# End of an expert stage: scatter products in six banks, VectorE adds whole rows and scales three of four, TensorE turns the normed rows row by row

**Trace summary.** The page is one execution under the profiler, slowest core; times in us unless marked ns, Lnnn a source line. Parts: engine busy times, 40 slices in busy tenths (PEclk is TensorE's granted clock), DMA queues, the critical chain, the costliest instruction groups (busy, mean ns, idle before and its releaser), DMA issues.

```text
span 1730.9 us, 21297 instructions
## 1 busy us (share of the span) xinstructions
PE 1606.9 (93%) x8997; PEld 828.1 (48%) x8997; DVE 634.1 (37%) x1078; ACT 445.7 (26%) x984; POOL 199.1 (12%) x131
## 2 busy tenths in 40 slices
PE   7999899999989978899999999898999998899787
PEld 4464534343233323488865688754344432333233
DVE  3564411120210215789971456533111212012047
ACT  3232401110101104422135665542111010111043
POOL 2302000000000004353404321000000000000022
PEclk9999999999999999999999999999999999999999
DMA  7007499999999995012120000273899999999941
GB/s 256 0 1 291 177 407 429 427 427 428 428 424 427 428 423 179 0 50 98 65 81 1 2 2 2 99 315 147 335 427 425 429 427 428 423 428 428 426 168 49
DMA packets 50909, 450.34 MB, mean 260 GB/s; under 512 B 4931, under 2 KB 7199, under 8 KB 25599
## 3 DMA queue, kind: packets, MB, share of 16 engines
q1 hardware_dynamic: 50288, 448.67, 62.6%
q0 software_dynamic: 288, 0.22, 0.0%
q10 hardware_dynamic: 239, 0.09, 0.0%
HBM read 446.87 MB, written 2.10 MB: 259 GB/s over the span
## 4 chain that ended last, share of the span: by engine, by line
PE 64%; DMA 16%; DVE 11%; ACT 6%; issue 3%; DVEq 0%; ACTq 0%
PE banks L2029 27%; PE banks L1410 10%; DMA ring<-in_moe_w_down 7%; DMA ring<-in_moe_w_up 6%; DVE misc L2439 4%; PE banks L1660 4%; DMA ring<-in_moe_w_gate 4%; PE banks L1918 3%; PE banks L2006 3%; PE banks L1566 2%; PE banks L1625 2%; PE banks L2057 2%; PE banks L2085 2%; PE banks L1493 1%; DVE misc L2437 1%
## 5 line engine op out<-in xcount | busy, mean ns | idle before, releaser
L2029 PE MATMUL banks<-ring,misc 128*64 128x512 f32 x2048 | 459.3, 599 | 29.4 <-DMA ring<-in_moe_w_up 19.5
L2029 PEld LDWEIGHTS banks<-ring,misc 128*64 128x64 f32 x2048 | 143.8, 138 | 315.8 <-issue 277.2
L2029 PE MATMUL banks<-ring,hid_t 128*64 128x512 f32 x976 | 217.6, 595 | 15.4 <-DMA ring<-in_moe_w_down 12.8
L2805 DVE TENSOR_TENSOR work<-work,banks 128x512 f32<-128x512 f32 x32 | 33.7, 1052 | 465.7 <-PE banks L2029 465.7
L1347 ACT ACTIVATE misc<-banks 32x512 f32<-32x512 f32 x64 | 37.5, 586 | 456.5 <-PE banks L2029 456.1
L2029 PEld LDWEIGHTS banks<-ring,hid_t 128*64 128x64 f32 x976 | 68.4, 137 | 154.8 <-issue 138.1
L746 POOL TENSOR_TENSOR ring<-ring 128x2048 f32<-128x2048 f32 x2 | 10.9, 5456 | 1114.0 <-DVE ring L2853 1114.0
L2820 DVE COPY misc<-banks 32x512 f32<-32x512 f32 x64 | 44.2, 691 | 225.2 <-PE banks L2029 224.8
L1410 PE MATMUL banks<-ring,xt 128*128 128x512 f32 (+1 forms) x296 | 124.9, 581 | 0.2
L2439 DVE SCALAR_TENSOR_TENSOR misc<-ring,conv_w,misc 128x512 f32<-128x512 f32 x96 | 93.9, 978 | 3.4
L1410 PEld LDWEIGHTS banks<-ring,xt 128*128 128x128 f32 x296 | 56.0, 190 | 66.2 <-issue 65.5
(11 more groups left out here) (363 smaller groups left out, 1893.7 us busy)
## 6 DMA issues: line engine op xcount, KB each, us to landing
ring<-in_moe_w_gate SPq DMA_DIRECT2D x64, 2048.0 KB, 21.4
ring<-in_moe_w_up SPq DMA_DIRECT2D x64, 2048.0 KB, 23.5
ring<-in_moe_w_down SPq DMA_DIRECT2D x58, 2048.0 KB, 24.7
ring<-in_gdn_w_in SPq DMA_DIRECT2D x8, 2048.0 KB, 8.9
ring<-in_ple_w_gate SPq DMA_DIRECT2D x4, 2048.0 KB, 21.5
ring<-in_moe_w_down SPq DMA_DIRECT2D x6, 1024.0 KB, 23.2
ring<-in_mla_w_out SPq DMA_DIRECT2D x2, 2048.0 KB, 23.4
misc<-in_moe_w_down SPq DMA_DIRECT2D x2, 2048.0 KB, 14.2
```

The costliest lines, as they stand in the source:

```text
L2029: mm = pe.matmul(psum[64 * f:64 * f + 64, bank, :], tokens(4 * kh + k), w[k][:, k, f * HALF:(f + 1) * HALF], start=(kh == 0 and k == 0), s ...
```

**Old kernel.**

| what | value |
|---|---|
| time, median of 3 | 1738.1 us (1737.76 to 1739.12) |
| profiled execution, own time | 1733.03 us |
| its span | 1730.9 us |
| TensorE busy | 1606.9 us (93%) |
| VectorE busy | 634.1 us (37%) |
| ScalarE busy | 445.7 us (26%) |
| granted TensorE clock, mean | 0.988 |
| last product group of layer 0 (L2029) | starts at 645.38 us, takes 7.11 us |
| first gate product of layer 0 (L1410) | starts at 668.63 us |
| first gate product of layer 1 (L1410) | starts at 1672.00 us |

**Computes.**

```
def rmsnorm(x, g):
    x32 = x.astype(jnp.float32)
    y = x32 * lax.rsqrt(jnp.mean(x32 * x32, axis=-1, keepdims=True) + NORM_EPS)
    return (y * g.astype(jnp.float32)).astype(x.dtype)
...
    for i in range(DEPTH):
...
        h = h + expert_choice_moe(rmsnorm(h, W['norm_ffn_g'][i]), W['moe_w_router'][i],
                                  W['moe_w_gate'][i], W['moe_w_up'][i], W['moe_w_down'][i])
        gate = jax.nn.sigmoid(rmsnorm(h, W['norm_ple_g'][i]) @ W['ple_w_gate'][i])
        h = h + (p[i] @ W['ple_w_proj'][i]) * gate
```

**Change tried.** The last scatter of a layer writes its products `g` = 2 to 5 into banks 0 to 3, and only `g` = 6 and 7 wait for banks 6 and 7. In the norm that follows ("ple"), VectorE adds both halves of a row, adds epsilon to the sum of squares of the first half, and then finishes the row before: the reciprocal, the second half and, for rows 0 to 2, also the first half. ScalarE keeps the squares, the roots and the first half of row 3. TensorE turns rows 0 and 1 of all blocks, then row 2, then row 3.

```diff
+        def scatter_bank(q, g):
+
+            return g - 2 if q == NQ - 1 and 2 <= g < 6 else 6 + g % 2
...
-                if f != f_last:
+                if f != f_last and name[:3] != "ple":
                     act.wait_ge(sq_done, 4 * (NJ * i + j) + 1)
                     act.activation(s, s, ACT.Identity, bias=eps[:, :]).then_inc(sq_done, 1)
...
-            if name not in ("mix0", "last"):
+            if name not in ("mix0", "last") and (name[:3] != "ple" or j == NJ - 1):
                 act.wait_ge(rstd_done, NJ * i + j + 1)
                 dst, src = half(j, 0, name)
                 act.activation(dst, src, ACT.Copy, scale=rstd[:, j:j + 1]).then_inc(xn_act, 1)
...
-                order = [k for k in range(KD) if banks.bank(st, k) < 6] + [k for k in range(KD) if banks.bank(st, k) >= 6]
-                for k in order if late else range(KD):
-                    if late and banks.bank(st, k) == 6:
-                        pe.wait_ge(*late)
-                    banks.claim(pe, st, k)
-                    for j in range(NJ - 1):
-                        turn(k, j)
+                else:
+                    first = list(range(KD))
+                second = [k for k in range(KD) if k not in first]
+                early = (0, 1) if late or name == "mix1" else (0, 1, 2)
+                for ks, js in ((first, early), (second, early), (range(KD), range(len(early), NJ - 1))):
+                    for k in ks:
+                        for j in js:
+                            if j == 0:
+                                if late and banks.bank(st, k) == 6:
+                                    pe.wait_ge(*late)
+                                elif late and banks.bank(st, k) < 4:
+                                    pe.wait_ge(late[0], late[1] - 5 + banks.bank(st, k))
+                                banks.claim(pe, st, k)
...
+                    if q == NQ - 1:
+                        pe.wait_ge(moe_sem["hid_done"], NE + L.done["hid_done"])
...
-                        if g >= 2:
+                        if q == NQ - 1 and g >= 2:
+                            if g >= 6:
+                                pe.wait_ge(moe_sem["scat_free"], 8 * q + g - 5 + L.done["scat_free"])
+                        elif g >= 2:
...
+                    if name[:3] == "ple" and j < NJ - 1:
+                        dst, src = half(j, 0, name)
+                        dve.tensor_scalar(dst, src, rstd[:, j:j + 1], None, ALU.mult).then_inc(xn_act, 1)
...
-                        dve.tensor_tensor(hv, hv, psum[:, 6 + g % 2, :], ALU.add).then_inc(moe_sem["scat_free"], 1)
-                        if q == NQ - 1 and f == 0 and j:
-                            norm(f"ple{l}", j - 1)
+                        dve.tensor_tensor(hv, hv, psum[:, scatter_bank(q, g), :], ALU.add).then_inc(moe_sem["scat_free"], 1)
+                        if q == NQ - 1 and f == 1:
+                            i = NJ * norm_no[f"ple{l}"] + j
+                            dve.wait_ge(sq_done, 4 * i + 1)
+                            s = half_ss[:, 2 * j:2 * j + 1]
+                            dve.tensor_scalar(s, s, EPS, None, ALU.add).then_inc(sq_done, 1)
+                            if j:
+                                norm(f"ple{l}", j - 1)
```

More of the change, by code:

```diff
@@ L1376, in turn @@
                 def turn(k, j):
-                    if k % 4 == 0 or (late and j < NJ - 1):
+                    if k % 4 == 0:
                         pe.wait_ge(xn_dve if k >= 4 else xn_act, NJ * i + j + 1)
                     return pe.transpose(psum[:, banks.bank(st, k), j * P:(j + 1) * P], xn[:, j, k * P:(k + 1) * P], ident[:, :])
-                if name == "mix1":
+                if late:
+                    first = [k for k in range(KD) if banks.bank(st, k) < 6]
+                elif name == "mix1":
@@ L1382, in turn_xn @@
                     first = [k for k in range(KD) if k not in (4, 5)]
[L1383 to L1386, removed]
-                                    banks.claim(pe, st, k)
-                                if j < 2 or k % 4 == 0:
-                                    pe.wait_ge(xn_dve if k >= 4 else xn_act, NJ * i + j + 1)
-                                pe.transpose(psum[:, banks.bank(st, k), j * P:(j + 1) * P], xn[:, j, k * P:(k + 1) * P], ident[:, :])
@@ L1391, in turn_xn @@
-                    for k in range(KD):
-                        turn(k, NJ - 1).then_inc(st.filled, 1)
-                    return
-                order = [k for k in range(KD) if banks.bank(st, k) < 6] + [k for k in range(KD) if banks.bank(st, k) >= 6]
-                for k in order if late else range(KD):
-                    if late and banks.bank(st, k) == 6:
-                        pe.wait_ge(*late)
-                    banks.claim(pe, st, k)
-                    for j in range(NJ - 1):
-                        turn(k, j)
+                else:
+                    first = list(range(KD))
@@ new lines, in turn_xn @@
+                second = [k for k in range(KD) if k not in first]
[9 more added lines that the diff above has]
+                                banks.claim(pe, st, k)
+                            if j < 2 or k % 4 == 0:
+                                pe.wait_ge(xn_dve if k >= 4 else xn_act, NJ * i + j + 1)
+                            pe.transpose(psum[:, banks.bank(st, k), j * P:(j + 1) * P], xn[:, j, k * P:(k + 1) * P], ident[:, :])
@@ L2056, in scatter @@
                             pe.wait_ge(moe_sem["scat_free"], 8 * q + L.done["scat_free"])
-                        pe.matmul(psum[:, 6 + g % 2, :], sc[:, q, j, :], ybuf[:, j // NT, f * HALF:(f + 1) * HALF],
+                        pe.matmul(psum[:, scatter_bank(q, g), :], sc[:, q, j, :], ybuf[:, j // NT, f * HALF:(f + 1) * HALF],
                                   start=True, stop=True).then_inc(moe_sem["scat_in_psum"], 1)
```

**Effect.** New time over old: 0.9966, so close to no change.

The changed kernel took 1731.0 us (median of 5, 1729.7 to 1733.0), the kernel before, beside it, 1738.6 us (median of 5, 1737.8 to 1739.7). The ratio is 0.9966, with a 95% interval from 0.9952 to 0.9980: faster by 3.5 to 8.3 us. Run again with more executions, it came out at 0.9979 (0.9968 to 0.9989), 3.6 us. The two intervals share 0.9968 to 0.9980. The prediction had 1735.1 us, a ratio of 0.9983.

What follows compares the result with a forecast made beforehand. The prediction took ScalarE as the limit before, at 2.83 us a row, and VectorE after, at about 2.65. Saving 1.5 us in each of two layers gave 1738.1 - 2 x 1.5 = 1735.1 us, 8 times in 10 between 1733.4 and 1737.3.

Steps and rivals of the forecast that it cites:

- ScalarE is the limit, 2.83 us a row; VectorE takes over at about 2.65: Norm after the last scatter: ScalarE's 2.83 us row falls to about 1.8, and VectorE limits at about 2.65 a row.
- The pause for the square: In VectorE's row, the epsilon waits about 0.2 us for the first half's square (0.74), which outlasts the second add.
- 1.5 us saved in each layer: Stage end: the last turn starts about 10.8 us after the first add, where 12.28 passed before.
- the 1.09 that the forecast took: TensorE's eight turns of row 2, taken to last 1.09 us and just fit under row 3's scaling.
- The extra banks only keep products ahead of VectorE: Last scatter: the added banks were claimed only to keep TensorE's products ahead of VectorE, with no saving of their own.
- Turning row 2 apart costs nothing: TensorE's turning: row 2's eight turns, 1.09 us, cost nothing if they fit under row 3's scaling; they just do.
- What follows moves whole: Work after the last turn (xt copies, token sums, GpSimd's weight sums, gate products) starts from it and keeps its length.
- a fixed starting point: The kernel before's whole time, taken as 1738.1 us, from which 1.5 us was subtracted for each of two layers.

**Why the prediction was right in its main mechanism and too small in its size.**

**The main cause.** Each of the two stage ends, from the last expert product to the first gate product, went from 23.25 (23.26 in layer 1) to 21.53 us, in two traces each. That is 3.45 us of the span. The end of a stage runs over the adds of the last scatter, the norm of four rows and TensorE's turning of them. It takes two parts of the change together. With the division of work alone (VectorE takes epsilon, whole rows and three rows' scaling) the stage end took 24.58 us; with the changed order of turning and the banks but the old division 23.41; with everything but the order of turning (rows 0 to 2 turned block by block again, "blockwise" below) 25.50 in layer 0 and 24.72 in layer 1; with everything but the six banks 21.64. In the runs with the division of work but not the order, part of the loss is a lower clock: at the full clock, by an estimate from rows, both would come to 23.0. So VectorE's work lets the rows be ready sooner, and TensorE can use it only if it turns them as they come.

**"ScalarE is the limit, 2.83 us a row; VectorE takes over at about 2.65."** The mechanism is right, from the fourth add on: the adds before it keep the pace of TensorE's products, 0.86 us apart. VectorE's row took 2.53 us. The epsilon and the reciprocal behind it start 0.07 us apart, not the 0.16 that one of them lasts alone, since they overlap. The pause for the square, put at 0.2, was 0.19. On ScalarE the epsilon took 0.29 us, on VectorE 0.15. The Trainium skill, "ScalarE: Activation LUTs", Rules for kernel authors, has about 0.3 us for each activation with a bias operand, and a part per element on top, and advises VectorE for additions and multiplications; the trace agrees, with these two numbers and with 0.72 us on ScalarE against 0.49 on VectorE for scaling half a row.

**"1.5 us saved in each layer."** This is the step that failed: the term was mis-sized, and 1.72 us was measured. From the first add to the end of the last turns 13.37 us passed before (655.15 to 668.52) and 11.49 after (657.72 to 669.21), 1.88 less; the forecast put the end 11.9 after the first add. The 0.4 lies in two terms. VectorE reached row 3's adds 6.86 us after the first add, not 7.1. And from the end of these adds (665.86) to the end of ScalarE's last scaling (668.02) 2.16 us passed, where the forecast took 2.4 for the last row's square, root, reciprocal and scaling. The end of the turns came 1.19 us after that, 0.10 more than the 1.09 that the forecast took.

**"The extra banks only keep products ahead of VectorE."** Right, and they are worth 0.11 us a layer. What the forecast put at nothing is their wait: TensorE waits for the semaphore `hid_done` once more in front of the last scatter, and its first product starts 0.16 us later in each of the four kernels that have this wait than in the two that lack it (idle 1.71 us in front of it, against 1.55). The wait was never taken out alone. 1.88 less 0.16 is the 1.72 measured, and by these two prices the banks with their wait give nothing. The new turning code also waits more often between the turns of other stages; there it costs nothing, the first 24 turns in front of the experts took 2.80 us before and after.

**"Turning row 2 apart costs nothing."** True: row 3 was scaled at 668.02, and TensorE began to load it at 668.07, as the loads of row 2 ended. But it is too weak, as without it there is no gain. The forecast looked only at whether eight turns fit under row 3's scaling, and not at what block order would have cost once row 2 came sooner: 22 turns behind it, 2.6 us at the full clock, and 4.95 at half. Nor did it see that TensorE, left with nothing to turn, can fall to half its clock. It did so in both layers with the division of work alone and with blockwise turning, in one of the two layers with the old division and the new order, and in none of the five traces of the kernel before, of the changed kernel and of its version with two banks. The Trainium skill, "TensorE: Matmul & The Clock Gate", Part 1: The HAM clock gate, says that the gate sets one of two clocks by how busy the array has been; by that rule, the traces agree in two stretches: the granted clock was 0.50 after a stretch with 0.33 us of turns in 2 us, and 1.00 where 1.28 us had been turned in the same 2 us. In a third it did not fall: with the old division and the new order TensorE did 0.30 us of work in 2 us of layer 0, and the clock stayed at 1.00. What decides between the first and the third is not shown.

**"What follows moves whole."** Right: the tail was 58.88 us against 58.90, the gate stage of layer 0 67.30 against 67.33.

**The total.** Predicted 3.0 us, and measured 7.6 between the medians of the first comparison, 5.9 by its ratio, 3.6 by the second. The profile accounts for 3.45 in the stage ends. Another 0.35 us lies outside the span (time less span 2.09 us before, 1.74 after); it appeared in every kernel with the new division of work and not in the one without it. Together 3.8 us, a ratio of 0.9978, which lies in both intervals. The measured 1731.0 us lies 4.1 under the forecast 1735.1 and below 1733.4, the lower end of its range: 0.45 us of this is the mis-sized term, 0.35 the time outside the span, which the forecast put at nothing. The other 3.3 are not shown to come from the change. Part of them goes with the clock: the five executions of the changed kernel had a mean of 0.9844, at which the kernel before would take 1735.9 us by the line through its 40 executions, 4.6 more than their mean, an estimate. The kernel before took 1737.0 us in 30 other executions, not 1738.6, and moved between 1732.4 and 1740.9 with its granted clock. The forecast took 1738.1 as a fixed starting point; with three executions between 1737.8 and 1739.1 it looked like one, while the traced execution at 1733.0 already said otherwise.

How a trace hides this, by windows of the mixer of layer 0, which the change does not touch, before:
```profile
20.00:57.00 37.00, 34.54 (x102) 17.56 (x101) 15.34 (x56) 8.83 (x28) 6.27 (x2) 1.00 0.35 129
143.00:205.00 62.00, 57.20 (x224) 27.85 (x222) 31.83 (x55) 19.84 (x40) 11.97 (x7) 1.00 0.66 271
```
and after:
```profile
20.00:57.00 37.00, 34.55 (x97) 17.27 (x96) 13.95 (x54) 8.59 (x28) 6.58 (x2) 0.95 0.34 129
143.00:205.00 62.00, 58.99 (x223) 28.54 (x221) 30.54 (x50) 20.22 (x41) 11.97 (x7) 0.97 0.64 261
```
The clock column is 1.00 in both stretches before and 0.95 and 0.97 after. The changed kernel's traced execution reached the last expert product of layer 0 2.41 us later than before's and lost 0.96 more between the two stage ends, which gave back 3.45. Compared by their spans, the two traces show nothing.

**What stays open.** Whether the change also raises the mean clock elsewhere. It was 0.9831 over before's 40 executions and 0.9839 over 8 of the changed kernel, a difference about as large as the uncertainty of the two means. With the division of work alone the two stage ends were 2.7 us longer in all, with blockwise turning 3.7, and yet neither kernel was slower as a whole (ratios 0.9993 and 1.0000), so the rest of them was faster. By an estimate it was in good part the clock. In the traces the granted clock was 0.93 over each stage end of the first, and 0.87 and 0.93 over those of the second, which takes 0.0020 and 0.0029 off the mean over the span. Yet their mean clocks, 0.9838 and 0.9824, were no lower than those of the kernel before beside them, 0.9832 and 0.9823. So the rest of these programs ran at a clock 0.0026 and 0.0030 higher, worth 2.5 and 2.9 us by the line. They were 3.4 and 3.5 us faster there than the kernel before (median times less the time outside the span and the two stage ends). Why the rest got a higher clock is not shown. Single traces do not tell where: the long mixer of layer 1 alone took between 410.2 and 413.9 us in the eight traces.

**What to carry to other kernels.**

Taking work off a limiting engine pays only if the next one can use the results in the order in which they now come. Here the gain came only from the new division of work and TensorE's new order of turning together, and each alone made the stretch longer, the division of work because TensorE also fell to half its clock. Measure such a change by the stretch between two events on either side of it, which repeated to 0.01 us, and not by two spans that move by 8 us. And count an added wait in front of a stage as a term of its own.

**What the runs showed of the hardware.**

- A stretch with almost no TensorE work can cost twice: with blockwise turning TensorE did 0.33 us of work from 664 to 666 us, its granted clock was 0.50 from 666 on, and 22 turns took 4.95 us instead of 2.62. It need not: with the old division of work and the new order it did 0.30 us in the same 2 us, and the clock stayed at 1.00.
- The same kernel's time goes with its mean granted clock over 40 executions, 0.97 us for 0.001, from 1733.7 us on average at 0.987 to 1740.9 at 0.980.
- In the four kernels with one more wait in front of a scatter, on a semaphore that had long reached its value, TensorE's first product came 0.16 us later. More waits between the turns of another stage cost nothing: 24 turns took 2.80 us with and without them.
- Two VectorE operations of one element a partition start 0.07 us apart though each lasts 0.15.
- Fourteen instructions moved from ScalarE to VectorE came with 0.35 us less between the time and the span. Why is open.
